# The first loads of a two-block transformer kernel: another order and a second issuing queue

## What was changed

The conditioning rows get a tile of their own, `cond_rows`, in memory that is used later for the sums of the conditioning. ScalarE's queue issues their three loads and then the nine table loads of layer 0, which no longer wait for the turn of the conditioning rows. SyncE loads the identity first, then x in quarters, one ahead of each of the first four weight pieces; the rotary tables, the band and the context come behind the fourth. TensorE turns quarters 0 and 1 of x before the first product, quarter 2 behind product 0 and quarter 3 behind product 1. ScalarE takes the squares of x between these, and those of the context in the second column block. The diff:

```diff
--- before.py
+++ after.py
@@ -216,6 +216,7 @@
     ctx_first = sbt("ctx_first", [P, TT, D], at=at_gv)
 
     ada_sum = [sbt("ada_sum0", [P, CH], at=at_sum0), sbt("ada_sum1", [P, CH], at=at_junk2)]
+    cond_rows = sbt("cond_rows", [P, 2, P], at=at_sum0)
     ada_last = [sbt(f"ada_last{i}", [P, CH], at=at(60 + 2 * i)) for i in range(2)]
     ctx_sb = sbt("ctx_sb", [P, TT, D], at=at(88))
     yB = [sbt(f"yB{i}", [P, TT, CH], at=at(32 + 4 * i)) for i in range(2)]
@@ -281,8 +282,10 @@
     acc_free = [sem(f"acc_free{p}") for p in range(2)]
     t_full = [sem(f"t_full{b}") for b in range(2)]
     t_free = [sem(f"t_free{b}") for b in range(2)]
-    x_loaded, consts, staged_in, params = sem("x_loaded"), sem("consts"), sem("staged_in"), sem("params")
-    cond_s, staged_clear, one_s = sem("cond_s"), sem("staged_clear"), sem("one_s")
+    x_in, ctx_loaded = [sem(f"x_in{c}") for c in range(4)], sem("ctx_loaded")
+    ident_in, cond_in = sem("ident_in"), sem("cond_in")
+    consts, staged_in, params = sem("consts"), sem("staged_in"), sem("params")
+    cond_s, staged_clear, first_clear, one_s = sem("cond_s"), sem("staged_clear"), sem("first_clear"), sem("one_s")
     ctx_n, gate_full, gate_rows = sem("ctx_n"), sem("gate_full"), sem("gate_rows")
     x_sq = sem("x_sq")
     stat, rstd = sem("stat"), sem("rstd")
@@ -565,6 +568,18 @@
             return xs["xc".index(s)][:, i, n * CH:(n + 1) * CH]
         return hy[(n - SHARED) // 2][:, i, (n % 2) * CH:(n % 2 + 1) * CH]
 
+    def table_rows(l):
+
+        r0, pairs = 0, []
+        for name, n in (("norm1_g", 16), ("norm2_g", 16), ("attn_out_g", 8), ("sgu_out_g", 8)):
+            pairs.append((staged[r0:r0 + n, 0], layer_rows(name, l, n)))
+            r0 += n
+        pairs.append((staged[r0:r0 + 8, 0], t["b_s"][ds(l, 1)].rearrange("o h p -> (o h) p")))
+        pairs.append((staged[0:88, 1], layer_rows("conv_b", l, 88)))
+        for k in range(3):
+            pairs.append((staged[0:88, 2 + k], t["conv_w"].rearrange("l k n -> (l k) n")[ds(l * 3 + k, 1)].rearrange("o (r p) -> (o r) p", p=P)))
+        return pairs
+
     block_guard = nc.Block()
     block = block_guard.__enter__()
 
@@ -577,27 +592,19 @@
                 sp.wait_ge(w_free[s][h], r)
                 sp.dma_start(raw[s][:, ks], src[:, ks]).then_inc(w_loaded[s][h], 16)
 
-        sp.dma_start(x_sb[:], t["x"][0].rearrange("(t p) d -> p t d", p=P)).then_inc(x_loaded, 16)
-        for dst, name in ((ident, "ident"), (cos, "cos"), (sin, "sin"), (band, "band")):
-            sp.dma_start(dst[:], t[name]).then_inc(consts, 16)
-        sp.wait_ge(staged_clear, 1)
-        for r0, n, src in ((0, 16, t["c_2"][0]), (16, 16, t["c_ctx_2"])):
-            sp.dma_start(staged[r0:r0 + n, 0], src.rearrange("(r p) -> r p", p=P)).then_inc(staged_in, 16)
-        sp.dma_start(staged[0:96, 1], t["b_ada_2"][0].rearrange("(r p) -> r p", p=P)).then_inc(staged_in, 16)
-        sp.dma_start(ctx_first[:], t["ctx_2"][0].rearrange("(t p) d -> p t d", p=P)).then_inc(x_loaded, 16)
+        x_rows = t["x"][0].rearrange("(t p) d -> p t d", p=P)
+
+        def x_chunk(c):
+            sp.dma_start(x_sb[:, :, c * CH:(c + 1) * CH], x_rows[:, :, c * CH:(c + 1) * CH]).then_inc(x_in[c], 16)
+
+        sp.dma_start(ident[:], t["ident"]).then_inc(ident_in, 16)
+        x_chunk(0)
         def stage_tables(l):
 
             for b in range(2):
-                sp.wait_ge(t_full[b], 1 if l == 0 else unit(0, U_TAB + b)[1])
-            r0 = 0
-            for name, n in (("norm1_g", 16), ("norm2_g", 16), ("attn_out_g", 8), ("sgu_out_g", 8)):
-                sp.dma_start(staged[r0:r0 + n, 0], layer_rows(name, l, n)).then_inc(staged_in, 16)
-                r0 += n
-            sp.dma_start(staged[r0:r0 + 8, 0], t["b_s"][ds(l, 1)].rearrange("o h p -> (o h) p")).then_inc(staged_in, 16)
-            sp.dma_start(staged[0:88, 1], layer_rows("conv_b", l, 88)).then_inc(staged_in, 16)
-            for k in range(3):
-                src = t["conv_w"].rearrange("l k n -> (l k) n")[ds(l * 3 + k, 1)].rearrange("o (r p) -> (o r) p", p=P)
-                sp.dma_start(staged[0:88, 2 + k], src).then_inc(staged_in, 16)
+                sp.wait_ge(t_full[b], unit(l - 1, U_TAB + b)[1])
+            for dst, src in table_rows(l):
+                sp.dma_start(dst, src).then_inc(staged_in, 16)
 
         def stage_tables2():
 
@@ -611,7 +618,6 @@
                 for name, r0, n in (("hy_conv_w_2", 36 * k, 24), ("ssd_conv_w_2", 36 * k + 24, 12)):
                     sp.dma_start(staged[r0:r0 + n, 1], t[name][0, k].rearrange("(r p) -> r p", p=P)).then_inc(staged2, 16)
 
-        stage_tables(0)
         for l in range(2):
             def ada_load(a):
                 piece(rows(w_ada2, a % 4 * CH, 4, (l * ADA_LAYER + a // 4) * CH), *place(ADA_AT[l, a]))
@@ -623,6 +629,12 @@
                         piece(rows(w_in2, l * D + n * CH, 4, col), *product_place(l, "in", c, n))
                     else:
                         ada_load(n)
+                    if (l, c) == (0, 0) and n < 3:
+                        x_chunk(n + 1)
+                if (l, c) == (0, 0):
+                    for dst, name in ((cos, "cos"), (sin, "sin"), (band, "band")):
+                        sp.dma_start(dst[:], t[name]).then_inc(consts, 16)
+                    sp.dma_start(ctx_first[:], t["ctx_2"][0].rearrange("(t p) d -> p t d", p=P)).then_inc(ctx_loaded, 16)
                 if c == 0:
 
                     for dst, src in (
@@ -887,6 +899,13 @@
                 act_.wait_ge(t_full[b], k)
                 nc.scalar.activation(table2[:, at_:at_ + n], tb[b][:, 0:n], ACT.Copy).then_inc(t_free[b], 1)
 
+        act_.wait_ge(first_clear, 1)
+        for r0, n, src in ((0, 16, t["c_2"][0]), (16, 16, t["c_ctx_2"])):
+            nc.scalar.dma_start(cond_rows[r0:r0 + n, 0], src.rearrange("(r p) -> r p", p=P)).then_inc(cond_in, 16)
+        nc.scalar.dma_start(cond_rows[0:96, 1], t["b_ada_2"][0].rearrange("(r p) -> r p", p=P)).then_inc(cond_in, 16)
+        act_.wait_ge(staged_clear, 1)
+        for dst, src in table_rows(0):
+            nc.scalar.dma_start(dst, src).then_inc(staged_in, 16)
         act_.wait_ge(t_full[0], 1)
         nc.scalar.activation(silu_c[:].rearrange("p a k -> p (a k)"), tb[0][:, 0:32], ACT.Silu).then_inc(t_free[0], 1)
         act_.drain().then_inc(cond_s, 1)
@@ -895,12 +914,6 @@
         split_hi(0, 1)
         chunk_hi(0, U_N1, 1, T_N1, n1_high)
         split_hi(1, 1)
-        chunk_hi(0, U_N1, 2, T_N1, n1_high)
-        chunk_hi(0, U_N1, 3, T_N1, n1_high)
-        act_.wait_ge(x_loaded, 16)
-        for i in range(TT):
-            for c in range(4):
-                square_sum(x_sb[:, i, c * CH:(c + 1) * CH], x_parts[:, i, c:c + 1], junk_first).then_inc(x_sq, 1)
 
         for l in range(2):
 
@@ -932,8 +945,14 @@
                     split_hi(*later_place(l, "in", c, n, 2))
                     if (l, c, n) == (1, 0, 0):
                         chunk_hi(l, U_N1, 3, T_N1, n1_high)
-                    if (l, c, n) == (0, 0, 1):
-                        act_.wait_ge(x_loaded, 32)
+                    if (l, c) == (0, 0) and n < 2:
+                        chunk_hi(l, U_N1, 2 + n, T_N1, n1_high)
+                        for k in (2 * n, 2 * n + 1):
+                            act_.wait_ge(x_in[k], 16)
+                            for i in range(TT):
+                                square_sum(x_sb[:, i, k * CH:(k + 1) * CH], x_parts[:, i, k:k + 1], junk_first).then_inc(x_sq, 1)
+                    if (l, c, n) == (0, 1, 0):
+                        act_.wait_ge(ctx_loaded, 16)
                         for i in range(TT):
                             for k in range(4):
                                 square_sum(ctx_first[:, i, k * CH:(k + 1) * CH], c_parts[:, i, k:k + 1], junk_first).then_inc(x_sq, 1)
@@ -1340,6 +1359,7 @@
                 at = x_sb[:, i, ds(c * CH, CH)]
                 nc.vector.tensor_tensor(at, at, acc[p][i][:], ALU.add).then_inc(acc_free[p], 1)
 
+        nc.vector.memset(cond_rows[:], 0.0).then_inc(first_clear, 1)
         nc.vector.memset(staged[:], 0.0).then_inc(staged_clear, 1)
         for s in range(NS):
             for h in range(2):
@@ -1435,13 +1455,11 @@
             dve.drain()
             nc.vector.tensor_scalar(hdn_a[:], hdn_a[:], 3.1415925, -3.1415925, ALU.min, ALU.max).then_inc(sin_arg, 1)
 
-        dve.wait_ge(consts, 64)
         for l in range(2):
             if l == 0:
-                for c in range(4):
+                for c in range(2):
                     chunk_lo(0, U_N1, c, T_N1, 0, n1_low, n1_high)
-                    if c < 2:
-                        split_lo(c, 1)
+                    split_lo(c, 1)
 
             def evicted(c):
                 p, count = ACC[l, "in", c]
@@ -1538,12 +1556,15 @@
             for c in range(7):
                 for n in range(4):
                     split_lo(*later_place(l, "in", c, n, 2))
-                    if (c, n) == (0, 0):
-                        if l == 1:
```

(22 more changed lines are left out.)

## The program it belongs to

```python
for l in range(DEPTH):
    h = rms_norm(x, norm1_g[l])
    q, k, v, gu, gv = jnp.split(h @ w_in[l], splits, axis=-1)
    ...
# second block
mod = (jax.nn.silu(c) @ w_ada[i] + b_ada[i])[:, None, :]
mod_c = jax.nn.silu(c_ctx) @ w_ada[i] + b_ada[i]
...
hc = rmsnorm(h_ctx, norm1_w[i]) * (1.0 + csc1) + csh1
```

## Where the time went without the edit

| what | us |
|---|---|
| time, median of 3 (range) | 3505.95 (3505.89 to 3508.46) |
| profiled execution, its own time | 3512.35 |
| span of that execution | 3510.6 |
| TensorE busy in the span | 3413.7 |
| VectorE busy | 2373.0 |
| ScalarE busy | 1619.5 |

### One profiled run, no edit

One profiled execution on the slowest core, in us unless ns is written; L12 is line 12 of the kernel. 1 busy time (PEld: TensorE's weight loads), 2 busy tenths in 40 slices (PEclk: granted clock), 3 DMA queues, 4 the chain that ended last, 5 costly groups with the idle time before them and its releaser, 6 DMA issues.

```text
span 3510.6 us, 43114 instructions
## 1 busy us (share of the span) xinstructions
PE 3413.7 (97%) x15842; PEld 2809.5 (80%) x15842; DVE 2373.0 (68%) x2973; ACT 1619.5 (46%) x2146; POOL 33.4 (1%) x28
## 2 busy tenths in 40 slices
PE   7999999999999999999999999999999999999998
PEld 6888888887778888888888887778876788888886
DVE  5667888888666666777777676666676655555565
ACT  5545554555334555555555444234432544434343
POOL 0000000000000000000000000000000000000000
PEclk9999999999999999999999999999999999999999
DMA  7557777776767556777777773346613566666664
GB/s 235 153 168 221 224 228 230 221 223 217 232 221 231 149 175 218 223 230 231 232 229 239 257 245 109 102 137 198 215 33 120 168 211 212 209 206 215 201 222 156
DMA packets 368643, 697.56 MB, mean 199 GB/s; under 512 B 25439, under 2 KB 37744, under 8 KB 367600
## 3 DMA queue, kind: packets, MB, share of 16 engines
q1 hardware_dynamic: 368496, 695.53, 62.6%
HBM read 689.15 MB, written 6.29 MB: 198 GB/s over the span
## 4 chain that ended last, share of the span: by engine, by line
PE 64%; issue 22%; DVE 6%; DMA 3%; ACT 2%; DVEq 2%; SPq 0%; POOL 0%; ACTq 0%; POOLq 0%
PE acc L2164 16%; PE acc L2166 16%; PE acc L2165 16%; PE acc L2449 3%; PE acc L2450 3%; PE acc L2451 3%; DMA w_raw<-in_w_down 2%; DVE w_lo L1301 2%; PE turn L2371 1%; DVE ada_sum L1404 1%; PE turn L2185 1%; PE turn L2201 1%; ACT w_hi L813 1%; DVEq L1396 1%; PE acc L2661 1%
## 5 line engine op out<-in xcount | busy, mean ns | idle before, releaser
L1301 DVE TENSOR_TENSOR w_lo<-w_raw,w_hi 128x1024 fp32r<-128x1024 f32 x708 | 838.4, 1222 | 379.1 <-ACT w_hi L813 344.6
L813 ACT ACTIVATE w_hi<-w_raw 128x1024 fp32r<-128x1024 f32 x708 | 739.3, 1062 | 723.5 <-DMA w_raw<-in_w_up 319.0
L2164 PE MATMUL acc<-w_hi,in_h 128*128 128x512 f32 x1408 | 552.9, 393 | 0.0
L2166 PE MATMUL acc<-w_hi,in_l 128*128 128x512 f32 x1408 | 548.6, 390 | 0.0
L2165 PE MATMUL acc<-w_lo,in_h 128*128 128x512 f32 x1408 | 548.0, 389 | 0.0
L2103 DVE TENSOR_TENSOR w_lo<-w_raw,w_hi 128x1024 fp32r<-128x1024 f32 x252 | 303.1, 1223 | 197.4 <-ACT w_hi L1265 187.8
L1265 ACT ACTIVATE w_hi<-w_raw 128x1024 fp32r<-128x1024 f32 x252 | 264.9, 1060 | 331.4 <-DMA w_raw<-in_w_mlp 330.4
L2449 PE MATMUL acc<-w_hi,in_h 128*128 128x512 f32 x992 | 395.6, 399 | 8.4 <-DVE in_l L2079 4.3
L2451 PE MATMUL acc<-w_hi,in_l 128*128 128x512 f32 x992 | 389.0, 392 | 0.0
L2450 PE MATMUL acc<-w_lo,in_h 128*128 128x512 f32 x992 | 389.0, 392 | 0.0
L1404 DVE SCALAR_TENSOR_TENSOR ada_sum<-w_raw,silu_c,ada_sum 128x512 f32<-128x512 f32 x450 | 327.6, 750 | 31.4 <-issue 7.5
(11 more groups left out here) (364 smaller groups left out, 4724.6 us busy)
## 6 DMA issues: line engine op xcount, KB each, us to landing
w_raw<-in_w_up SPq DMA_DIRECT2D x352, 512.0 KB, 3.7
w_raw<-in_w_mlp SPq DMA_DIRECT2D x256, 512.0 KB, 3.7
w_raw<-in_w_in SPq DMA_DIRECT2D x200, 512.0 KB, 3.7
w_raw<-in_w_ada SPq DMA_DIRECT2D x192, 512.0 KB, 4.3
w_raw<-in_w_down SPq DMA_DIRECT2D x176, 512.0 KB, 4.9
w_raw<-in_w_o SPq DMA_DIRECT2D x64, 512.0 KB, 3.7
w_raw<-in_w_out SPq DMA_DIRECT2D x32, 512.0 KB, 3.7
K<-k_store SPq DMA_DIRECT2D x16, 256.0 KB, 6.4
```

The costliest lines, as they stand in the source:

```text
L813: nc.scalar.activation(hi[s][:, ks], raw[s][:, ks], ACT.Copy).then_inc(w_hi[s][h], 1)
L1301: nc.vector.tensor_tensor(lo[s][:, ks], raw[s][:, ks], hi[s][:, ks].bitcast(F32), ALU.subtract).then_inc(w_lo[s][h], 1)
L2164: nc.tensor.matmul(acc[p][i][:], high(kt)[:, tok], hi[s][:, k], start=(kt == first), stop=False)
L2166: last = nc.tensor.matmul(acc[p][i][:], low(kt)[:, tok], hi[s][:, k], start=False, stop=(kt == final))
```

## Timing with the edit

Change in run time: -0.21%.

Over 20 executions of each kernel the median went from 3509.0 us (3504.58 to 3516.95) to 3501.74 us (3497.34 to 3508.0). The ratio is 0.9979, with a 95% interval of 0.9973 to 0.9986: 7.4 us faster, 4.9 to 9.5 (3509.0 x 0.0021, 0.0014 and 0.0027). The kernel before has here a median 3 us above that of the three executions known earlier. The profiled execution of the changed kernel took 3501.27 us, with a span of 3499.5 us; TensorE is busy 3407.4 us of it (3413.7 before).

The account below looks back on a forecast made before the run. TensorE was taken to bound the kernel, so the start of its unbroken products counts: 13.6 us earlier, less 1.7 us for two turns of x, leaves 11.9 us. Forecast 3494.3 us, range 3490.5 to 3499.5.

Parts of the forecast that it names:

- What bounds the start: Start before the first product at 30.87 us: tables behind the conditioning rows land at 17.1 us, then all x is turned.
- the sum: First product after the tables: 6.3 us to the split of its first weights' half, so near 17.3 us, 13.6 us earlier.
- When the tables land: Table loads on ScalarE: issued by 7.4 us, plus 2.5 us landing and one for sharing engines: 11 us, 6.1 us earlier.
- The price of two turns between products: Two turns of x now between TensorE's products: 0.87 us each, 1.7 us off 13.6 us, leaving 11.9 us.
- ScalarE keeps ahead: Squares of x and the context move behind later weight splits; with a ring four pieces deep, ScalarE was expected to keep ahead.
- No later stage should give the gain back: After the start: the whole run of products moves earlier together, so the 11.9 us should remain.
- The prediction's way to a slower kernel: Tables land near 17 us, context's squares (some 6 us) hold up a second-column-block split: about 3514 us; chance of slower 0.04.
- The time: Whole kernel: 3494.3 us, range 3490.5 to 3499.5; chance 0.83 of faster by over 0.2%, 0.13 within 0.2%.

## Afterwards

### Why the prediction was right in its direction and wrong in its size

The main cause of the faster kernel is that TensorE's unbroken run of products begins earlier: the first product starts at 20.09 us instead of 30.87 us. Two causes make it up, and each was run alone. With only the turns of x moved between the products and the old loads, a mark behind product 4 (the turns of the spatial weights) stood 5.9 us earlier than in the first trace of before (54.06 against 59.98 us); with only the new loads it stood 4.3 us earlier (55.64 us); with both 9.46 us (50.52 us). The timed gains of the parts were 3.9 us (0.7 to 7.0) and 3.2 us (0 to 6.3), and of the whole 7.4 us (4.9 to 9.5) over 20 executions and 4.6 us (1.4 to 7.7) in a repeat over 11.

- **What bounds the start** was read rightly: the tables behind the conditioning rows, and the turns of all of x ahead of a first weight piece that was long split. In both orders the first product came as the sum had it behind the tables: 20.09 - 13.6 = 6.5 us with the change, where 6.3 us had been taken (the time to the first half of the split), and 13.8 us before. That the sum fits is in part luck: the second turn of x, for which it had no term, ends at 19.95 us, as late as the half split at 19.9 us.
- **When the tables land was mis-sized, and this is the step that failed.** The prediction put the last one at 11 us, with one microsecond for sharing the DMA engines. It was issued at 6.30 us, earlier than the forecast 7.4 us, but took 7.33 us to land: 13.6 us. With x and weights held back until the tables had landed, the same load took 1.71 us. In that run only the identity and the first quarter of x were issued beside the rows. So the other loads cost 5.6 us, not one. The forecast 2.5 us were those of the same load in the kernel before, where it was issued at 14.61 us, as the context load was ending (15.6 us), and stood ahead of the first weights (issued at 15.01 us) in one queue. That was no case of a small load beside large ones of another queue. A nearer warning was in the trace before: there the last conditioning rows, issued at 4.27 us with all of x ahead of them in their queue, took 6.44 us. The first product was thus 2.8 us later than forecast (20.09 against 17.3 us). The Trainium skill, "DMA: Bandwidth & Descriptors", section "Queues, rings and completion order", states that each DMA engine takes turns between the queues it has work for, a packet at a time. By that rule, short table rows would wait for a large packet of x or weights at each turn; the two landing times, 7.33 and 1.71 us, agree with it, though no run here shows the turns themselves.
- **The price of two turns between products** was right: 0.87 us each, at 26.95 and 33.31 us. The sum with the measured start is 10.78 - 1.74 = 9.0 us, and the traces have 9.46 us against the first trace of before and 8.9 us between the means. The lead at the mark that was forecast, 11.9 us, was passed once the rows landed early: with x and weights held back it was 12.7 us against the first trace of before.
- **ScalarE keeps ahead** held: TensorE is busy 79.9 of the 80 us from 20 to 100 us. The prediction's way to a slower kernel, tables landing near 17 us and the context's squares holding up a split, did not come.
- **"No later stage should give the gain back"** holds for work and waits, and is open for the clock at one place. In the first pair of traces the lead went 9.46, 7.86, 5.6, and back to 11.1 us at the end. The loss between 7.86 and 5.6 us was luck of the first trace of before: from 170 to 1090 us it took 920.1 us, and the traces of all other runs, two more of the same kernel among them, took 922.0 to 923.3 us for the same work. The loss from 9.46 to 7.86 us is one fall of the granted clock to 0.50 behind a wait of TensorE near 125 us, 1.6 us each time. It came in 4 of 4 traces with the new order and 1 of 3 of the kernel before, and on the means over three and two traces the lead went from 8.9 to 7.7 us there. Whether the new order brings it or chance did stays open: at the same wait in layer 1, which the change doesn't touch, the clock fell in 6 of 8 traces.
- **The time** also hung on the level that it was taken from: 3505.95 us was the median of three executions, and over 20 it is 3509.0 us. From that level a gain of 11.9 us gives 3497.1 us, inside the range. The forecast 3494.3 us took 11.65 us off 3505.95 us. The measured 3501.74 us is 7.4 us above it: 3.0 us are the level and 4.4 us the smaller gain (7.3 us between the medians), 2.8 of them the late tables. The other 1.6 us have the size of one clock fall, but no run shows that they are it, and they are within the interval of the timed gain.

### What to carry to other kernels

At a kernel's start, time the first product against the first operands that it needs; whatever of other chunks stands ahead of it in TensorE's order (here 7.5 us) can mostly go behind it. A second issuing queue frees small loads from the order of the first but not from the other loads under way (7.33 us against 1.71 us). Holding large loads back until the small rows that everything waits for have landed brought the first product from 20.09 to 16.41 us in one trace, with the time itself not yet ranked; price a small load by a trace in which the engines are full. For a gain of some 0.2% of a kernel's time, compare marks early in several traces as well as timed pairs, and take the level from many executions, not from three.

### What the hardware showed that was not expected

A short load's landing time rose from 1.71 to 7.33 us only because large loads of another queue were under way. And behind one and the same wait of TensorE, 2.5 us long, the granted clock fell to 0.50 for about three microseconds in one execution and stayed at 1.00 in the next of the same kernel. A stretch of some 500 us with several such waits took from 494.1 us at a mean granted clock of 0.98 to 504.2 us at 0.96, over eight traces that all keep this order; that the clock alone makes the difference isn't shown.

The start varies too. The 512-column matmuls of the kernel before are 0.63 us long at first. In its first trace they turned to 0.39 us at 34.41 us, in the second already at 32.30 us (timeline, first trace, then second):

```profile
34.41 0.39 PE L2166 MATMUL acc<-w_hi,n_l 128*128 128x512 f32 x1
```

```profile
32.30 0.39 PE L2164 MATMUL acc<-w_hi,n_h 128*128 128x512 f32 x1
```

The Trainium skill, "TensorE: Matmul & The Clock Gate", "Part 1: The HAM clock gate", states that the number of slow matmuls at a start varies between runs of the same kernel; these traces agree. The granted clock of the windows doesn't always show this: from 30 to 32 us it reads 0.50 in the first trace and 1.00 in the second, though the matmuls there are 0.63 us long in both. So at the start it is the length of the matmuls that tells.
